# Decoder layer on eight cores: in two of eight feed-forward blocks the token factor moves behind the up products; sums move to DVE; eight halvings

**Trace summary.** How to read it: one execution, slowest core, us unless ns; L and a number is a source line. 1 busy time by engine, 2 the same in 40 slices (tenths; PEclk the granted TensorE clock), 3 DMA queues, 4 the chain that set the end, 5 groups by cost and what they waited for, 6 DMA issues and landing times.

```text
span 1633.8 us, 25415 instructions; the slowest of 8 cores (1622.3 to 1633.8 us)
## 1 busy us (share of the span) xinstructions
PE 1488.3 (91%) x7088; PEld 645.1 (39%) x7088; DVE 1073.1 (66%) x1652; ACT 860.5 (53%) x1547; POOL 544.9 (33%) x689
## 2 busy tenths in 40 slices
PE   4988889999999999799999999888997799996999
PEld 2433443443333444343344444333332344443444
DVE  3522589668878788889886545988897756333331
ACT  2220266545687746577877523568988673331110
POOL 1133355445524455433113242542211421115110
PEclk9998899999999999899999999999998899998999
DMA  6999868896788586669699689376766187894797
GB/s 123 153 178 187 176 109 134 144 192 115 126 131 134 107 152 135 103 110 148 129 189 152 108 159 164 71 130 109 127 126 147 31 139 130 150 177 108 118 154 153
DMA packets 63062, 221.65 MB, mean 136 GB/s; under 512 B 7120, under 2 KB 7376, under 8 KB 62928
## 3 DMA queue, kind: packets, MB, share of 16 engines
q0 software_dynamic: 53424, 186.34, 70.3%
q1 hardware_dynamic: 9504, 33.70, 6.0%
HBM read 389.55 MB, written 16.78 MB: 249 GB/s over the span
## 4 chain that ended last, share of the span: by engine, by line
PE 65%; DVE 11%; issue 8%; ACT 7%; DMA 5%; POOL 3%; DVEq 0%; ACTq 0%; SPq 0%; POOLq 0%
PE pp L638 14%; PE pp L622 13%; PE pp L610 13%; PE pp L784 5%; PE pp L819 3%; DVE sc L1243 3%; PE pp L771 3%; PE pp L806 3%; PE pp L691 3%; DMA fw<-ffn_down 3%; ACT maskb L953 2%; PE pp L759 2%; DMA xs<-x 2%; ACT R L944 2%; PE pp L718 1%
## 5 line engine op out<-in xcount | busy, mean ns | idle before, releaser
L610 PE MATMUL pp<-hT,fw 128*128 128x512 bf16 x1408 | 350.5, 387 | 18.5 <-DVE hT L1089 9.1
L622 PE MATMUL pp<-hT,fw 128*128 128x512 bf16 x1408 | 345.7, 384 | 1.6 <-DVE gT L1105 1.1
L638 PE MATMUL pp<-gT,fw 128*128 128x512 bf16 x1408 | 331.1, 385 | 11.6 <-DMA fw<-ffn_down 9.3
L1404 POOL DMA_DIRECT2D fw<-ffn_up x176 | 97.1, 552 | 439.5 <-PE pp L622 344.3
L1243 DVE SCALAR_TENSOR_TENSOR sc<-R,wsgn,sc 128x512 f32<-128x512 f32 (+3 forms) x266 | 226.4, 870 | 13.9 <-ACT R L944 5.0
L944 ACT ACTIVATE R<-pp,wabs 128x512 f32<-128x512 f32 (+3 forms) x304 | 180.0, 635 | 60.2 <-DVE sc L1243 44.9
L610 PEld LDWEIGHTS pp<-hT,fw 128*128 128x128 bf16 x1408 | 135.1, 99 | 190.7 <-issue 44.1
L638 PEld LDWEIGHTS pp<-gT,fw 128*128 128x128 bf16 x1408 | 133.5, 99 | 188.0 <-issue 43.5
L622 PEld LDWEIGHTS pp<-hT,fw 128*128 128x128 bf16 x1408 | 135.2, 99 | 171.6 <-issue 23.3
L953 ACT ACTIVATE maskb<-sc,sm 128x384 bf16<-128x384 f32 (+13 forms) x98 | 128.3, 1309 | 24.7 <-DVE sm L1288 16.8
L1340 DVE TENSOR_TENSOR E<-E,mT 128x1024 bf16<-128x1024 bf16 x136 | 102.3, 762 | 51.7 <-ACT E L977 51.5
(11 more groups left out here) (196 smaller groups left out, 2102.9 us busy)
## 6 DMA issues: line engine op xcount, KB each, us to landing
fw<-ffn_up POOLq DMA_DIRECT2D x176, 512.0 KB, 6.9
fw<-ffn_down POOLq DMA_DIRECT2D x88, 512.0 KB, 7.4
mw<-mix_w POOLq DMA_DIRECT2D x46, 512.0 KB, 8.7
mw<-mix_w POOLq DMA_DIRECT2D x56, 384.0 KB, 6.4
xs<-x SPq DMA_DIRECT2D x32, 512.0 KB, 10.0
x<-xs SPq DMA_DIRECT2D x16, 512.0 KB, 9.2
out<-xs SPq DMA_DIRECT2D x16, 512.0 KB, 6.6
mw<-mix_w POOLq DMA_DIRECT2D x4, 400.0 KB, 7.8
```

The lines of the kernel that those rows point to most:

```text
L610: mm = e.matmul(bank(b), lhsT=wv[:, c, :], rhs=hT[:, c, :], start=c == 0, stop=c == 7)
L622: mm = e.matmul(bank(b), lhsT=wv[:, c, :], rhs=hT[:, c, :], start=c == 0, stop=c == 7)
L638: mm = e.matmul(bank(b), lhsT=fslot[i % FW_SLOTS][:, q % 16 * 128:q % 16 * 128 + 128], rhs=gT[:, f, :], start=f == 0, stop=f == 21)
L1404: e.dma_start(out=fslot[i % FW_SLOTS], in_=up_d[k][:, 2048 * j:2048 * j + 2048]).then_inc(d_fw[i % FW_SLOTS], 16)
```

**Old kernel.**

| | before |
|---|---|
| time, median of 3 runs | 1640.18 us (1635.13 to 1641.73) |
| profiled execution, its own time | 1635.35 us |
| its span, slowest core (5) | 1633.8 us |
| spans of the eight cores | 1622.3 to 1633.8 us |
| PE busy | 1488.3 us (91%) |
| DVE busy | 1073.1 us (66%) |
| ACT busy | 860.5 us (53%) |
| POOL busy | 544.9 us (33%) |
| chain that ended last | PE 65%, DVE 11%, issue 8%, ACT 7%, DMA 5%, POOL 3% |
| mean granted TensorE clock, core 5 | 0.968 |

**Task.**

```python
def rms_norm(x, g):
    return x * lax.rsqrt(jnp.mean(x * x, axis=-1, keepdims=True) + EPS) * g
def swiglu(h, w1, w3, w2):
    return (jax.nn.silu(h @ w1) * (h @ w3)) @ w2
...
x = x + 0.5 * swiglu(rms_norm(x, ffn1_norm), ffn1_w1, ffn1_w3, ffn1_w2)
h = rms_norm(x, mix_norm)
q, k, v, qi, ki, wi, u, g_attn, g_pool = jnp.split(h @ w_in, SPLIT_POINTS, axis=-1)
# the indexer scores all causal keys of each token; the 256 best are kept for attention
y_attn = dsa_attention(rope(rms_norm(q)), rope(rms_norm(k)), v, rope(qi), rope(ki), wi, 256)
y_pool = multiscale_pool(u, pool_w, pool_b, pool_scale)
merged = sigmoid(g_attn) * (y_attn @ proj_attn) + sigmoid(g_pool) * (y_pool @ proj_pool)
x = x + merged @ w_out
x = x + 0.5 * swiglu(rms_norm(x, ffn2_norm), ffn2_w1, ffn2_w3, ffn2_w2)
```

**Modification.** Blocks 0 and 7 (`RAW`) build `hT` as x * gain without the token factor. The factor, kept in a new tile `rawrb`, is multiplied on DVE onto each `u1` product ahead of Silu, and onto the product of Silu and `u3` after it. `hT` of these blocks is a thread of its own (letter `n`) with its own places in the orders. Sums of squares for all norms and the sum of the two gated branches (`mg`) go from POOL to DVE. `NIT` is 8 instead of 10. `SILU` has 170 ones of 176 where it had 105. The constants are loaded ahead of x. All orders and banks are written anew: DVE's begins with eight steps of the norm thread and then the eight of `hT`, PE's with the two norm products; at the end PE's has `...iiiiiiiiieeeedeedeee...` where it had `...iiiiiiiiiiiiddeeeee...`.

```diff
-NIT = 10
+NIT = 8
+RAW = (0, 7)
...
 # tensor
-                    if f == 0:
+                    if f == 0 and fb not in RAW:
                         e.wait_ge(v_fh, 8 * fb + 4 * half + 4)
                     for c in range(4 * half, 4 * half + 4):
+                        if f == 0 and fb in RAW:
+                            e.wait_ge(v_fh, 8 * fb + c + 1)
                         mm = e.matmul(bank(b), lhsT=wv[:, c, :], rhs=hT[:, c, :], start=c == 0, stop=c == 7)
...
-                        busy[b] = (v_g, n + 1)
+                        busy[b] = (v_uu, scaled(n)) if fb in RAW else (v_g, n + 1)
...
 # scalar
-                    e.activation(out=nrb, in_=bank(b), func=AF.Copy).then_inc(a_frb, 1)
+                    e.activation(out=rawrb if fb in RAW else nrb, in_=bank(b), func=AF.Copy).then_inc(a_frb, 1)
...
+                    if n // 22 in RAW:
+                        e.wait_ge(v_us, scaled(n))
+                        e.activation(out=th[n % 2], in_=th[n % 2], func=AF.Silu).then_inc(a_th, 1)
+                        continue
...
 # vector
-                elif kind == "fs" and step[1] == 0 and step[2]:
+                elif kind == "fs" and step[2]:
...
                     e.tensor_tensor(out=nacc, in0=nacc, in1=nsq[j % 2], op=ALU.add).then_inc(v_fa, 1)
...
+                    if fb in RAW:
+                        e.tensor_scalar(out=hT[:, j, :], in0=x_part(k, ch, j), scalar1=gcol[:, 2 * k, j:j + 1], scalar2=None, op0=ALU.mult).then_inc(v_fh, 1)
+                        continue
...
+                    e.wait_ge(a_frb, fb + 1)
+                    e.wait_ge(p_h1, n + 1)
+                    if n >= 2:
+                        e.wait_ge(v_g, n - 1)
+                    e.tensor_tensor(out=th[n % 2], in0=bank(BANK["u1", n, 0][0]), in1=rawrb, op=ALU.mult).then_inc(v_us, 1)
...
+                    if n // 22 in RAW:
+                        e.wait_ge(a_th, n + 1)
+                        e.scalar_tensor_tensor(out=th[n % 2], in0=th[n % 2], scalar=2.0, in1=u3, op0=ALU.mult, op1=ALU.mult).then_inc(v_uu, 1)
+                        e.wait_ge(v_uu, scaled(n))
+                        e.tensor_tensor(out=gT[:, n % 22, :], in0=th[n % 2], in1=rawrb, op=ALU.mult).then_inc(v_g, 1)
...
+                elif kind == "ms" and step[2]:
...
+                    e.tensor_tensor(out=macc, in0=macc, in1=msq[j % 2], op=ALU.add).then_inc(v_ma, 1)
...
+                elif kind == "mg":
...
+                    e.tensor_tensor(out=mg[:, m % 8, :], in0=half_a(m), in1=half_p(m), op=ALU.add).then_inc(v_mg, 1)
...
 # gpsimd: the same three kinds are taken out
 # sync
+            e.dma_start(out=cst, in_=cst_d).then_inc(d_cst, 16)
             for i in range(4):
                 e.dma_start(out=x_part(0, 0, 2 * i, 2), in_=x_d[:, 0, 1024 * i:1024 * i + 1024]).then_inc(d_x[i], 16)
-            e.dma_start(out=cst, in_=cst_d).then_inc(d_cst, 16)
```

More of the change, by code:

```diff
@@ L95, in ffn @@
                         need += [("ft", fb, j) for j in range(4 * half, 4 * half + 4)]
-                    parts = [("pe", 4 * MM)] + ([("act", 0.6)] if half else [])
+                    parts = [("pe", 4 * MM)] + ([("dve", 0.7)] if half and fb in RAW else []) + ([("act", 0.6)] if half else [])
                     yield need, ("u1", n, half), parts, None if half else (1, None)
                 for half in range(2):
-                    parts = [("pe", 4 * MM)] + ([("dve", 0.72)] if half else [])
+                    parts = [("pe", 4 * MM)] + ([("dve", 1.5 if fb in RAW else 0.72)] if half else [])
                     yield ([("u1", n - 1, 1)] if n and half == 0 else []), ("u3", n, half), parts, None if half else (1, None)
@@ L126, in ffn_norm, with ffn_input @@
                 need = [("wo", c, j)] if k else [("xl", c)]
-                yield need + ([("fs", fb, j - 2)] if j >= 2 else []), ("fs", fb, j), [("act", 0.62)] + ([("pool", 1.35) if fb else ("dve", 0.72)] if j else []), None
+                yield need + ([("fs", fb, j - 2)] if j >= 2 else []), ("fs", fb, j), [("act", 0.62)] + ([("dve", 0.72)] if j else []), None
             yield [("fs", fb, 7)], ("fr", fb), [("pe", 1.0), ("dve", 0.3), ("pool", 1.1)], (1, 1)
             yield [("fr", fb)], ("fb", fb), [("pe", 1.5), ("act", 0.62)], (1, 1)
+    def ffn_input():
+        for fb, (k, c) in enumerate(BLOCKS):
             for j in range(8):
-                need = [("fb", fb)] + ([("u3", 22 * fb - 1, 1)] if fb else [])
+                need = [("wo", c, j)] if fb in RAW and k else [("xl", c)] if fb in RAW else [("fb", fb)]
+                need += [("u3", 22 * fb - 1, 1)] if fb else []
                 yield need, ("ft", fb, j), [("dve", 0.73)], None
@@ L274, in merge @@
                     first += [("ga", m), ("lm", LOAD_AT[31 + d // 4, 3])]
-                last = [("pool", 1.4)]
+                last = [("dve", 0.72)]
                 yield first + ([("pp", m)] if c > 1 else []), ("pa", m), [("pe", 4 * MM), ("dve", 0.72)] + (last if c > 1 else []), (1, 1)
@@ L306, in merge_early @@
                 yield from next_mix(27 + d // 2, 3, ("ga", m))
-    return [mix_q, mix_pool, merge_early, ffn_norm, ffn, search, mix_in, attend_qk, merge, scores, attend_pv, mask_turn, stores]
-SILU = {n: s == "1" for n, s in enumerate("11001111100001111000011111111110011101110011110000011111111111111100011111111111011111111100000000001110110000011101111111111111111111001110000000000000000011000011110000010110")}
+    return [mix_q, mix_pool, merge_early, ffn_norm, ffn, search, mix_in, attend_qk, merge, scores, attend_pv, mask_turn, stores, ffn_input]
@@ L312 @@
+SILU = {n: s == "1" for n, s in enumerate("11110111111111111111111111111111111111111111111111111111111111111100111111111111111111111111011111111111111111111111111111111111111111111111111110111111111111111111111111111111")}
 ORDER = {
     "pe": (
-        "ddeeeeeeeeeeeeeeeeeeeeeeeeeeeeeeeeeeeeeeeeeeeeeeeeeeeeeeeeeeeeeeeeeeeeeeeeeeeeeleeeeeeeeeeeeeeeeeeeeeeeeeeeddeeeeeeeeeeeeeeeeeeeeeeeeeeeeeeeeeeegegeee"
-        "eeeggeggeeeeeeeeeeggeeeaggjjjdeeeegejeeedeeajjahjeeeeeeekeeleeeeeaaeeeejeeeeeheeheeeeeaeaekeeeeeeekelheeeeeeaehbekeeeeeebbeeeeeeeeeeeebbeeeeeekeeheeee"
@@ L316 @@
[L316 to L323, removed]
@@ new lines @@
+        "ebbeekeelheeeeheeeeebeeekkehheeeeeeeekkgeegeeeeeeeggggeeeeeeeeeggeeeeggjjajjeeejeeeeeeggejejejaaeejeeeegjejgeeeeejeeeajaeejeeeeejjeeeeejeeeeeaaejleege"
+        "eeejeeeeejaiiijihiiiiijhiikhiikjiiikhjeejhilekihkijeeiejiiiiiihiieeiijiiejjeiiiikkjhieheijkhkiihebelkkeeehhbeeedbekeeheeekdhbbeekeheeeekeebbeheekeheek"
+        "lheekehbeeeeeekehkeeeeheeeeeekghekhgeekeekheeggggheekeekeeggeaeeeggejeeeejeeeegjgjjeejaaeegejjeeeedejegeejejjedeejeeajgeejajjejeeeeeejjeeeeeeeejeeeaja"
+        "eeeejeeeeeeeejejeaiiijelieliiieejjiiijieieijhieieejhjeiiiijiikiihiekjhijieijikkjhiiejheekhjekeehjkeijheeellkjkeejheeehjeeeejjeeeekehkeejheeeeiekhekeej"
@@ new lines @@
+        "heeeeeekkhheeikhkeeheeeeeeekekiieeeeeeillieeehheeeikheeeeikekeeeeeeeeeeheeiekeheeeeeheebeeeeekebeehebeeekkehheeeekeheebbeeeekeeeeeeeeehekeeeekblbeeeel"
+        "eedehheeeeeeeeeeekdekehheeebekeeekhheeekeeeekehheeeeekekhheeeeeeekehkgehgeeekkeeggggeeeeeeeeeggaeegejjgeeeejeejegjjaagejeeejjejeeeggjaajjeeeeeejjecjee"
+        "jeecaejaecjeecejcejecccjeececejecjcjccejeegcaijeeejjeiejljlijjiecjheiehieijjeieeejjeiieeeeejjeiejieeeejjeeiekihjekeeeeejhkeeejheekhjiekehjeekhekjjehee"
+        "kehjeejjkeekehjeehjekhlejkijekejleeejheeeehekeeejhekheeeeejikhjkhikhikjkiihihkhikhikbhkhkhjbkblkdlhdhbkhkbhkheeeeekeeeeekbbehheeeeeeeeeeeeekbekehhecee"
@@ L326 @@
+        "eecekheekeecekeeeeehceeeeehekeceeekhheeeeeeeeceeeckcceeeeeheeeeeekekeeleeeeleceehhceeeeccceeckkeehheeeckeekehheeceeeeeeekekehheeeekhekeekhheeeeeekkhhe"
+        "ckekhheceekeheekeekeceeecciiiiiciiciiiiiiiiieeeedeedeeeeeeeeeeeeeeeeeeeeeeeeeeeeeeeeeeeeeeeeeeeeeeeeeeeeeeeeeeeeeeeeeeeeeeeeeeeeeeeeeeeeeeeeeeeeeeeeee"
         "eeeeeeeeeeeeeeeeeeeeeeeeeeeeeeee"
@@ L332 @@
[L332 to L335, removed]
@@ L336 @@
-        "EEE"
+        "dddddddddEEEEEEEEEEEEEEEEEddddEdddEEdEEdggggggggggEEEEggggddEgdglddEdadgdgjjjEjjjgjEjajjajEhEEjjlfEfdjakaffEEfEjjfEfhhaaEElhkhEaEbEfEbfbfffbfbfhbbklhh"
+        "bgggghghgggkgEEggggEEggEgEjjjjajgjjEEjjgjjjEjgjjajaEjjgjgjEfjjEjfjjEjaaffjjEjEffjfjjEEajjaEgjljfEjjfEaijfjifjjihifjihihjfjfjiihjjhjijlhEjjfifiEjifkijf"
+        "ihiijjfjjfjdjfdjdhhjddjhjdhddbklhfbfbhfhfbhbfhffdbhbhlhkhbggggghgggEhhEhgEhgggghkddddggEadgEgdEjjEdjEgjjjdgjjjajajEjjjEjjjEggjjjjjEjdjjjgjjjjaajjjfEjj"
@@ new lines @@
+        "jEEfjjEjfjjjfaEjafEjjfjEEjEfjaijjilljfjiEfjjjifijijfjjjihijjjfijfijhjfiihhjjjiijjjhjijjjhhjhjjjjihjjljlkjhjfhjjjjfjhjfhfjhjhfjfjhhhfhEEEkEdEdldlfhhEfE"
+        "hdffEEfEhhEfEEbfEhbhdEEbhhEhbEddbEdEEhElkbblhhdhhbghgghghghhgghghhgEkEggggEggaEgjjEgjjjjjjgjjjajaEgjjEjEjgjjjjjajjajgjEjjjjEcjjEjjjajEajffcEjcjjfjjfjj"
+        "cEjcfjjcjfjjjfEjjagcjjiEcjjjjjljjjljijjjEjhjihfjijjfjEEjfjijjjjjfjjEiEjfjjjjEifhjjfjhjjhjhjijjhjhjjjhjhjjjjjjhjjhjjhjjljkjjjlfhjjhfjjhhfjfjjhhfhjjjfdh"
```

(118 more changed lines are left out.)

37 lines of the change are left out of this document (9 added, 28 removed).

**Predicted.** PE, busy 91% of the span, was taken to bound the kernel. Gains of 6 us at the start, 11 at the hand-over to block 7 and 2 in the middle made 19 off 1640: 1621 us, range 1602 to 1637.

**Effect.** The kernel now needs 5.2% less time.

| | before | after |
|---|---|---|
| ratio of the times | 1 | 0.948 (95% interval 0.943 to 0.953) |
| lowest time | 1635.13 us | 1552.91 us |
| profiled execution, its own time | 1635.35 us | 1554.67 us |
| its span, slowest core | 1633.8 us | 1553.1 us |

What follows compares the result with a forecast made beforehand.

Steps and rivals of the forecast that it cites:

- the start: Start of the kernel: up products begin at 22.7 us, when the second norm product ends, instead of 29.1; about 6 us gained.
- the hand-over to block 7: Before block 7: PE's 15.4 us gap shrinks to about 1.4 plus 4 us of norm products; about 10 us gained, 1 more by clock.
- between the ends the loads nearly cancel: Between the two ends: work added to and taken from DVE and ACT nearly balances, so little time changes there.
- the middle at minus 2 us: Between the two ends: 2 us gained, as the search gets a fifth shorter but few PE waits end at it.
- The balance of DVE's busy time: Between the ends: DVE takes over sums of 75 us, loses tanh products of 45 us and halvings' steps of about 30 us.
- The other side's case: Middle: some 40 more ACT table loads and DVE's sums add 25 us of PE waits, giving 1646 us; slower given 0.07.
- some 2 us of new DVE work fits under PE's 3.45 us: Up products with unscaled x: the factor's new DVE work, some 2 us per up pair, fits under PE's 3.45 us.

**Why the prediction was wrong.**

The forecast was 19 us off 1640: 6 at the start, 11 at the hand-over to block 7, 2 in all the rest. Measured: 5.2%, about 85 us.

**Main cause.** The gain is a joint one of the lighter work beside PE and the orders of steps written for it. All of the new work in the old orders takes 0.995 of the time before; the old work in the new orders (with x still unscaled in blocks 0 and 7) 1.013; both together 0.948. Each engine takes its steps in a written order and stands still at the first that isn't ready. Taking steps away from such an order frees the engine, but not the steps that PE waits for in fixed places: with two of ten halvings gone and nothing else moved, DVE was busy 24 us less and the time stayed at 1.000. With all of the new work in the old orders PE waited 17.8 us for the masked exponentials, in the kernel after 3.6 us. The new orders have little room for the old work: ten halvings put back cost 3.5%, the sums back on POOL about 2.7%, the old tanh products 1.2%.

**The step that failed** was "between the ends the loads nearly cancel", and with it the middle at minus 2 us. Blocks 1 to 6 gave 57 us, and another 8 came between them and the last `wo` product. A balance of busy time doesn't answer what PE waits for: PE's idle time fell from 145.5 to 92.5 us and its busy time, for the same matmuls, from 1488 to 1461. The rewritten orders were read only at the two ends; their effect elsewhere got no term, and they carry most of the result. The trace of before could not give that sum, but it bounded it: PE's idle time outside the two ends was some 110 us (145.5 less 23 at the start and 13 around block 7), and the range should have reached into that.

**The balance of DVE's busy time** looks right (1073 us before, 1056 after), by luck. Counted out, DVE got 109 sums (77 us) and 88 products for the factor (61 us) and lost 67 tanh products (46 us) and the steps of the halvings (24 us): 68 us more, not 17 less. What the sum had no term for is that DVE's other steps grew shorter when the sums left POOL. With the sums alone back on POOL, DVE is busy 1048.5 us with 109 steps fewer, and 1056.2 in the kernel after.

**The start** was forecast at 6 us, with up products from 22.7 us on. The second norm product ended only at 24.8 us, as the last sums of squares came 2 us later than before. And the wait for `hT` was less than the 29.1 us suggest, as half of the first up product had run from 26.4 us on. The lead was 3.0 us from the third product on. It was lost again at the end of the up products: on each kernel's slowest core, with x scaled again the first down product came at 113.8 us and block 0 ended at 157.4; with x unscaled at 115.5 and 160.4.

What failed there is the overlap: that "some 2 us of new DVE work fits under PE's 3.45 us". By its size the work did fit: up to the 16th of the 22 pairs `gT` was never over 5.2 us behind PE, on any core, and in block 7 PE waited only once, for 2.0 us. But DVE's order has the sums of squares of the next chunk between these steps. They wait for ACT's squares, and those for x, which was in transfer from 80.7 to 101.8 us. DVE stood still for 4.4 and 3.6 us ahead of two of the sums, with the two products of one pair and the scaling of the next behind them; on all eight cores there are these two waits, 3.2 to 4.8 us each. Rows of the kernel after: from the chain of waits, from PE's waits in block 0, and DVE's and ACT's steps (start us, us, engine, line, operation, out<-in, count, idle before):

```profile
80.67 21.09 DMA xs<-x
```

```profile
PE pp L656 <- DVE gT L1143: 6.3, 1, 6.3
```

```profile
84.37 0.68 DVE L1128 TENSOR_TENSOR th<-pp,rawrb 128x512 f32<-128x512 f32 x1
89.47 0.69 DVE L1096 TENSOR_TENSOR nacc<-nacc,nsq 128x512 f32<-128x512 f32 x1 [4.42 <-ACT nsq L869]
93.75 0.69 DVE L1096 TENSOR_TENSOR nacc<-nacc,nsq 128x512 f32<-128x512 f32 x1 [3.60 <-ACT nsq L869]
...
108.61 0.68 DVE L1128 TENSOR_TENSOR th<-pp,rawrb 128x512 f32<-128x512 f32 x1
...
112.12 0.68 DVE L1128 TENSOR_TENSOR th<-pp,rawrb 128x512 f32<-128x512 f32 x1
...
114.42 0.69 DVE L1143 TENSOR_TENSOR gT<-th,rawrb 128x512 bf16<-128x512 f32 x1
```

```profile
92.95 1.15 ACT L869 ACTIVATE nsq<-xs 128x512 f32<-128x512 f32 x2 [3.59 <-DMA xs<-x]
```

After that `gT` was some 10 us behind. In this part of the order each step (scaling, Silu, two products) takes 3.5 us before the next begins, about as long as PE takes for a pair, so DVE did not catch up: when PE had finished the up products at 109.2 us, the last two pairs were still to be done. A kernel with these sums elsewhere in DVE's order was not tried.

**The hand-over to block 7** was forecast at 11 us and was right. With x scaled again in blocks 0 and 7 the kernel took 0.956 instead of 0.948, 13 us more. From the last `wo` product to the end it took 134.1 to 135.8 us on its eight cores, the kernel before 135.2 to 136.9, the kernel after 122.0 to 124.9. The pause of 15 us is gone.

**The other side's case**, that Silu between Exps costs some 40 more table loads and delays PE, came about in part (28 more loads, 57 against 29, 1283 ns each, some 36 us more on ACT) and did not turn the sign. With the old choice of Silu or Tanh put back in blocks 1 to 6, ACT had 22 loads fewer and DVE 44 products more, and the kernel took 1.2% longer. The likely reason, not tested apart, is that ACT is busy only 56% of the span. The Trainium skill, "ScalarE: Activation LUTs", section "What ACT_TABLE_LOAD costs", gives about 1283 ns for a load; the trace agrees with 1283 ns.

**What stays open.** How fast the old work would be in orders written anew for it was not tried: the steps put back stand where they were inserted by hand. In the kernel with ten halvings DVE's wait for the last count rose from 7.8 to 35.5 us, so part of its 57 us may be the placement. Nor was it separated which engine's order matters most.

**What to carry to other kernels.**

Where every engine runs a fixed order, don't sum the steps that a change removes, but bound the gain by the idle and low-clock time of the limiting engine in each stretch, and ask if the order is rewritten to use it. Test work and order apart, both ways; here each half alone gave between minus 0.5% and plus 1.3%, and the two together minus 5.2%. A scaling that is moved behind a product takes the norm off the path only if the engine that now scales keeps up; look in its written order for steps between the scalings that wait for something else, such as a transfer.

**What the runs showed of the hardware.**

- TensorE at the pause ahead of block 7 in the kernel before: mean granted clock 0.55 from 1498 to 1517 us, of two levels (1.2 and 2.4 GHz), and 1.00 in the same place after, where PE had no pause. The same 16 norm matmuls in the chain took 1.85 and 2.06 us there, and 0.79 and 1.10 us between up products. At the start of a kernel the 1.00 in such rows is no measurement, as the trace has no clock record before 29 us in the kernel after (32 before): its first eight up matmuls took 3.41 us, and eight later ones 1.73 us.

```profile
1498.00:1517.00 19.00, 9.36 (x29) 5.31 (x30) 6.93 (x11) 1.82 (x3) 3.56 (x3) 0.55 0.00 1
1517.00:1530.00 13.00, 13.00 (x61) 5.85 (x60) 3.44 (x5) 3.07 (x4) 2.19 (x4) 1.00 0.67 115
```

- DVE's multiply-adds of the scores (512 wide) grew shorter when POOL's 109 sums were moved, though nothing in them changed: 906 ns on average with eight halvings alone, 840 with the sums on DVE as well; 828 in the kernel after, 876 there with the sums back on POOL. First that kernel, then the kernel after (idle before them behind the last bar):

```profile
L1287 DVE SCALAR_TENSOR_TENSOR sc<-R,wsgn,sc 128x512 f32<-128x512 f32 x196 | 169.4, 876 | 4.7 <-ACT R L966 0.4 <-DVE sc L1287 0.2
L1384 DVE TENSOR_TENSOR E<-E,mT 128x1024 bf16<-128x1024 bf16 x136 | 107.1, 793 | 91.0 <-ACT E L999 90.7
```

```profile
L1293 DVE SCALAR_TENSOR_TENSOR sc<-R,wsgn,sc 128x512 f32<-128x512 f32 x196 | 160.1, 828 | 5.1 <-ACT R L966 1.3
L1390 DVE TENSOR_TENSOR E<-E,mT 128x1024 bf16<-128x1024 bf16 x136 | 94.1, 696 | 88.3 <-ACT E L999 87.9
```

Over the two rows that is 22 us of DVE's busy time (169.4 + 107.1 against 160.1 + 94.1). Over all of DVE's steps that both kernels have in equal number the durations add up to 1104 us with the sums on POOL and 1045 without, 60 us less, which pays most of the 77 us that the 109 sums themselves bring. In the old orders, with eight halvings, it is 34 us (1098 and 1063). The Trainium skill, "SBUF — State Buffer", section "SBUF: two separate sides", says that a DVE operation with two inputs in SBUF and a GpSimd operation that reads SBUF share a port pair, and that whichever comes second waits for the whole instruction. The longer means beside POOL's sums agree with it; they don't show the single waits.
